# Down projections of the two feed-forward blocks by seven block products, with w2 operands streamed from device memory

**Profiler page.** How to read it: one execution, slowest core, us unless ns; L and a number is a source line. 1 busy time by engine, 2 the same in 40 slices (tenths; PEclk the granted TensorE clock), 3 DMA queues, 4 the chain that set the end, 5 groups by cost and what they waited for, 6 DMA issues and landing times.

```text
span 1896.4 us, 36301 instructions; the slowest of 8 cores (1876.4 to 1896.4 us)
## 1 busy us (share of the span) xinstructions
PE 1785.4 (94%) x12527; PEld 974.4 (51%) x12527; DVE 1071.1 (56%) x2300; ACT 1046.1 (55%) x1479; POOL 223.7 (12%) x304
## 2 busy tenths in 40 slices
PE   6799999999798998899999999999999999999997
PEld 4675555576455665554444444444544444444442
DVE  4774656566466678776542555323637554265565
ACT  3565878888678888854430346046765452044411
POOL 0001333333233331000001000110000000000000
PEclk8899999999899999999999999999999999999987
DMA  8625887877889984213275343733004444034322
GB/s 190 186 80 80 196 171 152 166 127 140 180 181 206 229 175 103 103 64 149 102 227 95 107 150 109 150 61 62 12 20 159 156 156 150 1 117 156 127 112 89
DMA packets 126434, 246.42 MB, mean 130 GB/s; under 512 B 13872, under 2 KB 87856, under 8 KB 125488
## 3 DMA queue, kind: packets, MB, share of 16 engines
q0 software_dynamic: 85216, 86.53, 25.8%
q1 hardware_dynamic: 40896, 157.31, 25.1%
q10 hardware_dynamic: 144, 0.26, 0.0%
HBM read 241.44 MB, written 60.29 MB: 159 GB/s over the span
## 4 chain that ended last, share of the span: by engine, by line
PE 76%; DMA 8%; issue 6%; DVE 5%; ACT 4%; POOL 0%; DVEq 0%; ACTq 0%; SPq 0%; POOLq 0%
PE psum L785 28%; PE psum L831 15%; PE psum L660 8%; PE psum L643 5%; DMA wcs<-arena 5%; PE psum L869 3%; PE psum L842 3%; PE psum L850 3%; PE psum L713 2%; DMA arena<-dft 1%; PE psum L514 1%; ACT arena L1042 1%; PE psum L705 1%; PE psum L709 1%; PE psum L699 1%
## 5 line engine op out<-in xcount | busy, mean ns | idle before, releaser
L785 PE MATMUL psum<-arena 128*128 128x512 bf16 x2464 | 535.3, 379 | 2.7 <-DVE arena L1379 1.4
L785 PEld LDWEIGHTS psum<-arena 128*128 128x128 bf16 x2464 | 240.2, 98 | 295.4 <-issue 9.9
L660 PE MATMUL psum<-arena 128*128 128x129 bf16 x4096 | 316.0, 221 | 22.1 <-DVE arena L1348 20.9
L831 PE MATMUL psum<-arena 128*128 128x512 bf16 x1408 | 321.3, 391 | 0.0
L660 PEld LDWEIGHTS psum<-arena 128*128 128x128 bf16 x4096 | 252.7, 98 | 121.2 <-issue 90.9
L1537 DVE TENSOR_TENSOR arena<-psum,arena 128x512 f32<-128x512 f32 x264 | 180.6, 687 | 210.5 <-ACT arena L1068 163.9
L1038 ACT ACTIVATE arena<-psum 128x1024 bf16<-128x1024 f32 x244 | 243.5, 1023 | 76.6 <-PE psum L644 70.0
L1068 ACT COPY arena<-psum 128x512 f32<-128x512 f32 x264 | 152.3, 581 | 170.1 <-PE psum L785 169.7
L831 PEld LDWEIGHTS psum<-arena 128*128 128x128 bf16 x1408 | 140.0, 100 | 171.3 <-issue 43.4
L643 PE MATMUL psum<-arena 64*128 64x512 bf16 x512 | 177.2, 382 | 30.1 <-ACT arena L1033 11.9
L1042 ACT ACTIVATE arena<-psum,arena 128x1024 bf16<-128x1024 f32 x168 | 181.0, 1113 | 34.2 <-PE psum L644 30.3
(11 more groups left out here) (169 smaller groups left out, 1896.2 us busy)
## 6 DMA issues: line engine op xcount, KB each, us to landing
arena<-wcs SPq DMA_DIRECT2D x88, 896.0 KB, 6.4
wcs<-arena POOLq DMA_DIRECT2D x132, 256.0 KB, 6.6
arena<-x SPq DMA_DIRECT2D x48, 512.0 KB, 6.1
arena<-w POOLq DMA_DIRECT2D x44, 512.0 KB, 8.0
w2s<-w POOLq DMA_DIRECT2D x44, 256.0 KB, 6.9
arena<-dft SPq DMA_DIRECT2D x8, 1024.0 KB, 9.2
out<-arena SPq DMA_DIRECT2D x15, 512.0 KB, 2.6
arena<-w2s SPq DMA_DIRECT2D x4, 1792.0 KB, 9.9
```

The costliest lines, as they stand in the source:

```text
L660: i = mm(psum[:, c0:c0 + 129], lhsT=Pb[G % 4][:, idx * 128:(idx + 1) * 128], rhs=Vp[h // 2][:, kt, h % 2, 0:129], start=(pos == 0 and idx ...
L785: i = mm(bank(b), lhsT=left[:, kk, :], rhs=right[:, kk, :], start=(first and kk == 0), stop=(kk == 3), skip_group_check=True)
L831: i = mm(bank(b), lhsT=GT[j][:, t * 128:(t + 1) * 128], rhs=W2h[half][j], start=(j == 0), stop=(j == NJ - 1))
```

**Old kernel.**

| what | value |
|---|---|
| median of 3 runs | 1890.88 us (1888.18 to 2116.45) |
| profiled execution, its own time | 1897.73 us |
| span in its trace, slowest core | 1896.4 us |
| TensorE matmul busy | 1785.4 us, 94% |
| VectorE busy | 1071.1 us, 56% |
| ScalarE busy | 1046.1 us, 55% |
| matmuls of the down projections | 1408, busy 321.3 us |
| matmuls of the up projections | 2464, busy 535.3 us |
| mean granted TensorE clock, by core | 0.979 to 0.987 |
| device memory, mean | 159 GB/s |

**Task.**

```python
D_MODEL, D_FF = 1024, 2816
def swiglu(h, w1, w3, w2):
    return (jax.nn.silu(h @ w1) * (h @ w3)) @ w2

for i in range(2):
    hn = rms_norm(h, norm_mix_g[i])
    h = h + (even_mixer(hn, ...) if i == 0 else odd_mixer(hn, ...))
    hn = rms_norm(h, norm_ffn_g[i])
    h = h + swiglu(hn, ffn_w1[i], ffn_w3[i], ffn_w2[i])
return rms_norm(h, final_norm_g)
```

**Change tried.** The down projection is computed by seven products too: a block's gated activations (rows in two halves of 512 tokens, columns in two halves of 11 blocks) and w2 (two halves by two halves) give seven products of 4 token tiles by 11 matmuls. VectorE forms the sums of the activations in place (S1 in a buffer of its own), and adds each product's accumulator to the residual as it stands after that product. The seven operands of w2 are no longer held: they are read, one product's 11 blocks (1.44 MB) at a time, into two buffers in turn. They are made beforehand in 11 units for each layer: those of layer 0 stand among the units of the attention loop (55 now instead of 44, 3.9 steps apart instead of 4.9), those of layer 1 in the up and down stages of layer 0. The casts of w2 go. The unit after which the attention's output weights are fetched moves from 23 of 44 to 33 of 55, and two early weight fetches wait for other transfers than before. The final norms of the first 8 tiles take their sums of squares in the last up stage.

```diff
-for _u in range(4 * NP):
+for _u in range(len(UNITS)):
     for _k, _dc in ((1, 0), (2, 0), (3, 1), (4, 1)):
-        RAW_SUMS_AT.setdefault(8 + 49 * _u // 10 + _dc, []).append((_u, _k))
+        RAW_SUMS_AT.setdefault(8 + 39 * _u // 10 + _dc, []).append((_u, _k))
-WV23_AT, WOA_AT = 8, 23
+UNITS = [("up", 0, p, w) for p in range(NP) for w in range(2)] + [("down", 0, jj) for jj in range(NP)] + [("up", 1, p, w) for p in range(NP) for w in range(2)]
+WV23_AT, WOA_AT = 10, 33
+W2_UNITS_UP = {(0, 6): 0, (0, 8): 1, (0, 10): 2, (1, 1): 5, (1, 4): 6, (1, 7): 7, (1, 10): 8}
+W2_UNITS_DOWN = {(0, 0): 3, (0, 1): 4, (1, 0): 9, (1, 1): 10}
...
             def down(l, blk):
                 st = NT_AFTER.get((l, blk))
-                for g in range(16):
-                    half, t = g // 8, g % 8
-                    if st is not None and g % 2 == 0 and g >= 2:
-                        turn_nt(st, g // 2 - 1)
-                    b = free_bank("d", l, blk, t, half)
-                    pe.wait_ge(*(w2a_in.at(l) if half == 0 else w2b_in.at(l, blk)))
-                    for j in range(NJ):
-                        if g == 0 and j == 0:
-                            pe.wait_ge(*gated.at("12", l, blk, NP - 2))
-                        if g in (0, 4) and j == 20:
-                            pe.wait_ge(*gated.at("21" if g == 0 else "12", l, blk, NP - 1))
-                        i = mm(bank(b), lhsT=GT[j][:, t * 128:(t + 1) * 128], rhs=W2h[half][j], start=(j == 0), stop=(j == NJ - 1))
-                    i.then_inc(*grp.up("d", l, blk, t, half))
-                if st is not None:
-                    turn_nt(st, 7)
+                W, Z = [0] * 4, [0] * 4
+
+                def product(name, t, b, first, left):
+                    n = 14 * l + 7 * blk + DOWN.index(name)
+                    pe.wait_ge(*wb_in[n % 2].at(n))
+                    for j in range(NP):
+                        i = mm(bank(b), lhsT=left(j)[:, t * 128:(t + 1) * 128], rhs=BX[n % 2][j], start=(first and j == 0), stop=(j == NP - 1), skip_group_check=True)
+                    i.then_inc(*grp.up("d" + name, l, blk, t))
...
+                for t in range(4):
+                    W[t] = free_bank("dW", l, blk, t)
+                    pe.wait_ge(*gated.at("12", l, blk, 5))
+                    product("P1", t, W[t], True, A11)
+                for t in range(4):
+                    Z[t] = free_bank("dY", l, blk, t)
+                    pe.wait_ge(*gated.at("21", l, blk, NP - 1))
+                    product("P2", t, Z[t], True, A12)
+                for t in range(4):
+                    pe.wait_ge(*ev_dve.at("d", "P1", l, blk, t))
+                    pe.wait_ge(*s_sum.at("S2", l, blk))
+                    product("P6", t, W[t], False, S2)
+                    if st is not None:
+                        swap(Z[t], "nt", st, t)
+                        turn_nt(st, t, Z[t])
+                for t in range(4):
+                    swap(Z[t], "dZ", l, blk, t)
+                    pe.wait_ge(*s_sum.at("S1", l, blk))
+                    product("P5", t, Z[t], True, lambda j: S1g[:, j, :])
+                for t in range(4):
+                    pe.wait_ge(*ev_dve.at("d", "P5", l, blk, t))
+                    pe.wait_ge(*s_sum.at("S4", l, blk))
+                    product("P3", t, Z[t], False, S4)
+                for t in range(4):
+                    pe.wait_ge(*ev_dve.at("d", "P6", l, blk, t))
+                    pe.wait_ge(*s_sum.at("S3", l, blk))
+                    product("P7", t, W[t], False, S3)
+                    if st is not None:
+                        swap(Z[t], "nt", st, 4 + t)
+                        turn_nt(st, 4 + t, Z[t])
+                for t in range(4):
+                    pe.wait_ge(*ev_dve.at("d", "P7", l, blk, t))
+                    pe.wait_ge(*gated.at("12", l, blk, NP - 1))
+                    product("P4", t, W[t], False, A22)
...
+            def w2_sums(jj):
+                B11, B12, B21, B22 = w2raw[:, 0, 0], w2raw[:, 0, 1], w2raw[:, 1, 0], w2raw[:, 1, 1]
+                T1, T2 = w2sum12[:, 0], w2sum12[:, 1]
+                dve.wait_ge(*w2raw_in.at(jj))
...
+            def gated_sums(l, blk, name):
+                for a, b in S_GROUPS:
...
+                    if name == "S1":
+                        i = V.tensor_tensor(out=S1g[:, a:b, :], in0=A21, in1=A22, op=ALU.add)
+                    elif name == "S3":
+                        i = V.tensor_tensor(out=A21, in0=A11, in1=A21, op=ALU.subtract)
+                    elif name == "S2":
+                        i = V.tensor_tensor(out=A11, in0=S1g[:, a:b, :], in1=A11, op=ALU.subtract)
+                    else:
+                        i = V.tensor_tensor(out=A12, in0=A12, in1=A11, op=ALU.subtract)
...
             def down(l, blk):
-                st = NT_AFTER.get((l, blk))
...
+                st = NT_AFTER[(l, blk)]
+                first_sums(l, blk)
+                for t in range(2):
+                    add_part(l, blk, "P2", t)
+                root_nt(st)
+                apply_nt(st, 0)
+                for t in range(2, 4):
+                    add_part(l, blk, "P2", t)
+                apply_nt(st, 1)
+                last_sum(l, blk)
+                for t in range(4):
+                    add_part(l, blk, "P6", t)
+                    if t % 2:
+                        take_nt(st, t)
+                    apply_nt(st, t + 2)
+                if l == 0:
+                    w2_sums(W2_UNITS_DOWN[(blk, 0)])
...
             def gate(blk):
                 squares_nt(3 + blk, range(8))
+                act.wait_ge(*w2unit_out.at(NP - 1))
...
             def gate(blk):
+                dve.wait_ge(*w2unit_out.at(NP - 1))
...
             nc.gpsimd.dma_start(out=wk_s, in_=rows(w_in_d[:, 1024:1280])).then_inc(*wqkv_in["k"].up16())
-            pool.wait_ge(*xin[1][1].at(1))
+            pool.wait_ge(*xin[0][3].at(0))
             nc.gpsimd.dma_start(out=wv_s, in_=rows(w_in_d[:, 1536:1792])).then_inc(*wqkv_in["v"].up16())
+            pool.wait_ge(*wqkv_in["k"].at())
             nc.gpsimd.dma_start(out=wq_s, in_=rows(w_in_d[:, 512:768])).then_inc(*wqkv_in["q"].up16())
...
+            def load_b(n):
+                l, name = n // 14, DOWN[n % 7]
+                if n % 14 >= 2:
+                    sp.wait_ge(*grp.at("d" + DOWN[(n - 2) % 7], (n - 2) // 14, (n - 2) // 7 % 2, 3))
+                for o_, j0, j1 in B_PIECES[n % 2]:
+                    dma(out=view(o_, [128, j1 - j0, 512], BF16), in_=w2t_d[l][B_PLACE[name], :, j0:j1, :]).then_inc(*wb_in[n % 2].up16(n))
+
             def down_loads(l, blk):
-                sp.wait_ge(*gated.at("12", l, blk, NP - 1))
-                load_w2b(l, blk)
+                n = 14 * l + 7 * blk
+                load_b(n + 2)
                 if blk == 0:
                     load_w7(l, NP)
                     load_w7(l, NP + 1)
+                for i in range(3, 9 if blk == 0 else 7):
+                    load_b(n + i)
```

More of the change, by code:

```diff
@@ L90, in take_two, with swap @@
         return b, old0, old1
+    def swap(self, b, *key):
+        old, self.holds[b] = self.holds[b], key
+        self.book[("bank",) + key] = b
+        return old
     def of(self, *key):
@@ L248, in build_pass @@
     wcs_d = [nc.dram_tensor("wcs_%d" % l, [NP, 2, 128, 7, 512], BF16).ap() for l in range(2)]
-    w2s_d = [nc.dram_tensor("w2s_%d" % l, [2, 128, NJ, 512], BF16).ap() for l in range(2)]
+    w2t_d = [nc.dram_tensor("w2t_%d" % l, [7, 128, NP, 512], BF16).ap() for l in range(2)]
     out_d = nc.dram_tensor("out", [2048, D], F32, kind="ExternalOutput").ap()
@@ L299, in build_pass @@
         wsum_out = [count("wsum_out12"), count("wsum_out4")]
-        w2_cast = [count("w2_cast%d" % l) for l in range(2)]
-        w2a_in = count("w2a_in")
-        w2b_in = count("w2b_in")
+        w2raw_in = count("w2raw_in")
+        w2sum_made = count("w2sum_made")
+        w2unit_out = count("w2unit_out")
+        wb_in = [count("wb_in%d" % i) for i in range(2)]
+        s_sum = count("gated_sum")
         wuv_in = [count("wuv%d_in" % cb) for cb in range(4)]
@@ L422, in build_pass @@
         GT = [view(o_, [128, 1024], BF16) for o_ in GT_OFF]
-        W2h = [[view(o_ + j - j0, [128, 512], BF16) for o_, j0, j1 in pieces for j in range(j0, j1)] for pieces in (W2A_PIECES, W2B_PIECES)]
+        BX = [[view(o_ + j - j0, [128, 512], BF16) for o_, j0, j1 in pieces for j in range(j0, j1)] for pieces in B_PIECES]
+        S1g = view(165, [128, NP, 512], BF16)
+        wraw2 = [view(o_, [128, 2, 2, 512], BF16) for o_ in (207.5, 211.5)]
+        junk15 = view(147, [128, 512], BF16)
+        w2raw = view(196, [128, 2, 2, 512], BF16)
+        w2sum12 = view(177, [128, 2, 512], BF16)
+        w2sum4 = view(132, [128, 512], BF16)
         w7 = [[view(o_, [128, 7, 4, 128], BF16) for o_ in os_] for os_ in ((133, 140), (189, 207))]
@@ L427, in build_pass @@
         wsums = view(197, [128, 3, 4, 128], BF16)
```

(169 more changed lines are left out.)

95 lines of the change are left out of this document (56 added, 39 removed).

**Estimate beforehand.** TensorE's matmuls were taken to set the pace in the down projections. 41 - 12 - 10 = 19 us off 1890.9, the attention's terms cancelling, with more to gain if down-block waits hide: 1866 us, range 1833 to 1900.

**Outcome.** The edit cost 1.6% of the run time.

The changed kernel took 1926.01 us (median of 4 runs, 1921.04 to 1929.19) against 1890.52 us before; the ratio is 1.0163 with a 95% interval of 1.0128 to 1.0199. By that ratio it is 1.6% slower; the two medians lie 35.5 us apart. (Some executions, as the one of before with 2116.45 us, ran at a lower granted clock on one die; they enter no ratio, and the medians of the experiments are taken without them.)

A forecast was written before the change was run, and what follows sets the result against it.

The forecast's parts named there:

- seven products take 41 us off the four down blocks: Down projections: 308 matmuls a block instead of 352, 9.95 us off each of three blocks and 11.3 us off the last.
- sums on VectorE and late operand loads: Down blocks: transposes waiting for busy VectorE cost 12 us, operands arriving late in first blocks of a layer 10 us.
- the two cancel: Attention: about 10 us back from fetching output weights later, against 10 us more waits from closer units; net nothing.
- The gain: Attention, long VectorE wait for stores at 480 to 520 us: fetching output weights later gives back about 10 us.
- The loss: Attention, busy DMA at 600 to 640 us: units with about 9 us instead of 11 add 10 us of waits.
- strongest way to the other side: Attention: two-buffer load, sum, store chain misses 9 us a unit, holds VectorE 80 us, 1930 us; chance of slower 0.08.
- 41 us off the matmuls, 22 back: Down blocks: 41 us fewer matmuls, less 12 us of transpose waits and 10 us of operand waits, leaves 19 us.
- 10 forecast, at 261 GB/s: First down block of each layer: operands plus gate weights, 6.55 MB, take 25 us where 20 are free; 5 us twice.
- VectorE at the transposes (12 forecast): Down blocks: VectorE runs close to full, so transposes between products wait about 4 us in each of three blocks.
- 3.4 forecast: Down blocks: each VectorE sum of 5,632 elements takes about 3.4 us, four sums a block, 14 us a block.
- The last block was to gain 11.3 us: Last down block: at granted clock 0.81, 97 matmuls fill 25 us, so dropping 44 is worth 11.3 us.

**Why the prediction was wrong.**

The forecast was 1866 us, range 1833 to 1900; 1926 was measured. Its sum had three parts: seven products take 41 us off the four down blocks; sums on VectorE and late operand loads give 22 us of that back; in the attention a gain of 10 us and a loss of 10 us cancel. That makes 1872 us; the 6 us down to 1866 had no term.

**The main cause.** The attention became 52 us longer (logit matmuls 651.4 us first to last start before, 703.3 after), because the change asks for a unit of weight sums every 3.9 steps, 9.9 us, and the chain of load, sums and stores, through two buffers and GpSimd's program in order, took 11.0 us a unit in the mean. VectorE waits for it, 89.8 us in all instead of 22.4, and everything else in the loop waits behind VectorE. With the 55 units 4.4 steps apart, and two weight fetches renumbered so that they stay on their steps, the kernel took 1889 us: 37 us back. With 44 units, without those for w2 of layer 0, 4.9 steps apart, it took 1865 us, and with the same 44 units 3.9 steps apart 1918 us (one run): 53 us for the pace alone.

**The step that failed** is "the two cancel". The gain was sized well: in the run with 44 units 4.9 steps apart the logits span 640.3 us, 11 less than before, where 10 were forecast for the later fetch of the output weights. (The casts of w2, which GpSimd issued among the units before, are gone there too; no run takes the two apart.) The loss was taken as 10 us and is 63 (703.3 less 640.3), of which 52.5 are the pace and 10.5 the 11 units more. The forecast had noted that a unit has 9 us instead of 11, and then priced it from windows with a busy DMA; but the share of the DMA engines did not rise (0.83 before and 0.79 after from the first to the last unit). The price stood elsewhere, in the round of a unit. In GpSimd's timeline of before, a round of 11 to 14 us holds 4 to 6 us of waits for VectorE, which look like room. But the landing of a store is no constant: the store that frees the buffer for the next load landed in a median of 4.9 us with units 4.9 steps apart, of 6.0 at 4.4 steps and of 7.0 at 3.9, where the stores follow the load at once. With the 4.9 us of before, 2.4 us of issues ahead of it and 0.5 us behind it, a round would be an estimate of 8 us, under the 9.9 asked for; packed, it was 11.

The forecast named this as its strongest way to the other side, a chain that cannot keep the pace and holds VectorE 1.5 us in each of 55 units, 80 us, for 1930 us in all. The mechanism was the right one, and the cost was 63/55 = 1.1 us a unit. That its 1930 lies 4 us from the measured time is luck: 80 us on top of its own sum of 1872 are 1952.

**41 us off the matmuls, 22 back.** From the attention's end to the end of the span 15.8 us were gained, where 19 were forecast, but the parts were wrong both ways and the nearness is luck. The first three down blocks gained 14.3 us, where the sum left them 8: TensorE waited 7.3 us for operands (10 forecast, at 261 GB/s; 255 GB/s were moved at that place after the change) and 1.4 us for VectorE at the transposes (12 forecast). A sum took 3.36 us (3.4 forecast). In the first block an operand landed 16.10 us after its issue and the block gained 2.0 us; the third, during which no units of w2 were made, gained 7.3. Of the 30 us that the products take off these three blocks about 7 are still missing; the granted clock was 0.93 behind the waits in the first two (1050 to 1075 and 1250 to 1275 us), and no run takes this apart.

The last block was to gain 11.3 us, priced at the granted clock of 0.81 that the slowest core of before had there. At a clock of 1.00, on cores 0 to 5, the same matmuls took 75.7 to 75.8 us instead of 89.1, and from the first of them to the end 98.2 to 100.8 us passed, against 98.7 to 101.0 on all cores after the change: nothing was gained. There the end was already paced by VectorE's norms and not by the matmuls (on core 1 a tile every 6.6 us, with no wait for a matmul). The 11.7 us by which the block is shorter in the pair of slowest cores are the clock.

**What the sum did not have** is the end. In the last block SyncE issues the output stores only behind the last operand load; VectorE stood 18.0 us until the first of them had landed, and TensorE 8.2 us in front of the last product. With the stores moved between the loads the last block took 67.1 us instead of 77.4, and from its first matmul to the end 91.1 to 91.9 us passed by core: about 7 us of the forecast gain were held up by these stores.

**What to carry to other kernels.**

Background work that is placed at fixed steps of a busy loop has a round: the landing of its transfers plus the issues that stand in order between them. Read it from the issuing engine's timeline before packing the work closer, and leave room: here the landing on which the round hangs grew from 4.9 to 7.0 us by the packing itself, and a busy engine of the loop that waited in order for such a transfer stopped the others. A DMA share that stayed at 0.79 to 0.83 did not tell of it. Before a gain is priced at a low granted clock of the slowest core, look whether the other cores have that clock. And when a queue gets new loads that wait for compute, look at what was issued behind them in the same program: here the output stores.

**What the hardware showed that was not expected.**

- Which transfers of a burst of five by GpSimd land late depends on the order of issue: with the load ahead of all four stores the load had a median of 7.2 us and the stores 7.1, 7.1, 7.0 and 6.5; with the load behind the first two stores it had 8.7, the two stores ahead of it 3.2 and 3.7, and the two behind it 8.3 and 8.2. The round was about 11 us either way.
- The same store, the third of a unit, landed in a median of 4.9 us with units 4.9 steps apart before the change (5.0 with 44 units after it), 6.0 at 4.4 steps, and 7.0 (55 units) and 7.1 (44 units) at 3.9.
- In the attention the granted clock went with TensorE's waiting: from 600 to 640 us it was 0.86 after the change, with TensorE busy 27.09 us, and 1.00 before, with 33.66 us; from 480 to 520 us it was 0.87 before, with 28.31 us, and 0.99 after, with 35.88 us.
- Two cores of before, 6 and 7, ran their last down block at a granted clock that fell to 0.81, with TensorE busy throughout (89.1 us for the 352 matmuls on core 7). Cores 4 and 5 of the same die and the four of the other, just as busy, had 1.00 (75.7 to 75.8 us), and after the change the slowest core had 1.00 there. No run here shows why.
